# The branch for crowded expert groups placed ahead of the rounding of the last rows

**Profile.** How to read it: one execution, slowest core, us unless ns; L and a number is a source line. 1 busy time by engine, 2 the same in 40 slices (tenths; PEclk the granted TensorE clock), 3 DMA queues, 4 the chain that set the end, 5 groups by cost and what they waited for, 6 DMA issues and landing times.

```text
span 2162.5 us, 45013 instructions
## 1 busy us (share of the span) xinstructions
PE 2007.7 (93%) x18880; PEld 1401.7 (65%) x18881; DVE 1335.3 (62%) x2625; ACT 1027.7 (48%) x1779; POOL 246.4 (11%) x363
## 2 busy tenths in 40 slices
PE   6999999899998999899899999998999999989996
PEld 3666666557775675687665666776566666646774
DVE  2666666448895341789722326898666666538896
ACT  3344344227773340676523315766444444327774
POOL 1422222110001000100010001000322232100000
PEclk9999999999999999999999999999999999999999
DMA  9244333257885244788632356888311121125880
GB/s 396 90 160 149 123 131 136 107 184 284 287 315 190 98 169 158 263 305 302 225 109 101 117 198 232 300 304 293 113 53 66 46 70 46 46 81 188 282 308 31
DMA packets 56911, 381.21 MB, mean 176 GB/s; under 512 B 6400, under 2 KB 10624, under 8 KB 12144
## 3 DMA queue, kind: packets, MB, share of 16 engines
q1 hardware_dynamic: 51696, 373.00, 48.3%
q10 hardware_dynamic: 4608, 4.20, 0.6%
q0 software_dynamic: 384, 0.89, 0.1%
HBM read 373.96 MB, written 4.10 MB: 175 GB/s over the span
## 4 chain that ended last, share of the span: by engine, by line
PE 74%; DVE 16%; ACT 5%; issue 3%; DMA 1%; DVEq 0%; SPq 0%; ACTq 0%
PE ps L851 15%; DVE e_wlo L2857 7%; PE ps L1515 5%; PE ps L1519 5%; PE ps L1518 5%; PE ps L801 4%; PE ps L777 4%; PE ps L757 4%; PE ps L1304 3%; PE ps L992 3%; DVE bufx L2876 3%; PE ps L812 2%; PE ps L1471 2%; ACT e_whi L1722 2%; PE ps L1404 2%
## 5 line engine op out<-in xcount | busy, mean ns | idle before, releaser
L2857 DVE TENSOR_TENSOR e_wlo<-ring,e_whi 128x1024 fp32r<-128x1024 f32 x384 | 455.0, 1220 | 70.1 <-ACT e_whi L1722 68.6
L1722 ACT ACTIVATE e_whi<-ring 128x1024 fp32r<-128x1024 f32 x384 | 402.5, 1060 | 114.7 <-PE ps L1519 111.9
L851 PE MATMUL ps<-bufh,ring 128*128 128x384 f32 x1024 | 390.2, 503 | 2.0 <-ACT scratch L1722 0.6
L1515 PE MATMUL ps<-e_whi,e_hs 128*128 128x512 f32 x512 | 211.1, 412 | 35.7 <-DVE e_wlo L2857 32.5
L851 PEld LDWEIGHTS ps<-bufh,ring 128*128 128x128 f32 x1024 | 176.2, 190 | 92.6 <-issue 16.4
L1722 ACT ACTIVATE scratch<-ps 128x384 f32<-128x384 f32 (+6 forms) x311 | 109.1, 368 | 214.3 <-PE ps L851 53.0
L1519 PE MATMUL ps<-e_whi,e_hs 128*128 128x512 f32 x512 | 200.7, 392 | 0.0
L1518 PE MATMUL ps<-e_wlo,e_hs 128*128 128x512 f32 x512 | 200.1, 391 | 0.0
L2994 POOL TENSOR_SCALAR bufx<-bufo,x_gb 128x384 f32<-128x384 f32 x56 | 37.6, 686 | 1065.8 <-DVE bufo L2294 1065.8
L1515 PEld LDWEIGHTS ps<-e_whi,e_hs 128*128 128x128 f32 x512 | 96.2, 188 | 77.6 <-ACT e_whi L1722 52.2
L2389 DVE SCALAR_TENSOR_TENSOR scratch<-scratch,par 128x386 f32<-128x386 f32 x192 | 128.4, 669 | 4.8
(11 more groups left out here) (311 smaller groups left out, 3416.1 us busy)
## 6 DMA issues: line engine op xcount, KB each, us to landing
ring<-in_moe SPq DMA_DIRECT2D x192, 1024.0 KB, 4.9
ring<-in_w_ada SPq DMA_DIRECT2D x96, 1024.0 KB, 5.5
ring<-in_gdn_w_in SPq DMA_DIRECT2D x32, 1024.0 KB, 6.9
ring<-in_gdn_w_out SPq DMA_DIRECT2D x8, 1024.0 KB, 5.0
ring<-in_gqa_w_in SPq DMA_DIRECT2D x6, 1024.0 KB, 5.0
ring<-in_gqa_w_out SPq DMA_DIRECT2D x4, 1024.0 KB, 6.9
ring<-in_mla_w_out SPq DMA_DIRECT2D x4, 1024.0 KB, 8.1
ring<-in_mla_w_in SPq DMA_DIRECT2D x3, 1024.0 KB, 5.0
```

What stands on the lines that cost most here:

```text
L851: last = mm(ps[:, head_bank(n, m), 0:T], w[:, m % 2, kt, :], bufh[:, kt, :], start=(kt == 0), stop=(kt == KT - 1))
L1515: first = mm(out, parts[0], whi, start=start, stop=False)
L1722: return op(out, in_, ACT.Copy, **kw)
L2857: return tt_(e_wlo[:, b, :], w, e_whi[:, b, :].bitcast(F32), ALU.subtract)
```

**Starting point.**

| what | before |
|---|---|
| median of 3 runs | 2161.22 us (2159.14 to 2164.48) |
| profiled execution: its own time | 2164.33 us |
| profiled execution: span | 2162.5 us |
| TensorE (PE) busy | 2007.7 us, 93% |
| VectorE (DVE) busy | 1335.3 us, 62% |
| ScalarE (ACT) busy | 1027.7 us, 48% |
| granted TensorE clock, mean | 0.978 |
| `split_low` (line 2857) | 384 instructions, 1220 ns each |

**Computes.**

```python
def _moe(h, router_w, router_b, w_gate, w_up, w_down):
    ...
    best_group = jnp.argmax(group_score, axis=-1)          # one of 4 groups of 4 experts for each token
    ...
    combine = jnp.einsum("tk,tke->te", w, jax.nn.one_hot(e_idx, N_EXPERTS, dtype=jnp.float32)).astype(h.dtype)
    hid = jax.nn.silu(jnp.einsum("td,edf->tef", t, w_gate)) * jnp.einsum("td,edf->tef", t, w_up)
    out = jnp.einsum("tef,efd->td", hid * combine[..., None], w_down)
    return out.reshape(B, N, D)
```

**Patch.** The branch on `crowded` is moved ahead of the rounding, scatter and additions of the last group, and these stand in both arms. The flag is loaded ahead of the last expert's down products on TensorE, and behind the last hidden transpose on ScalarE and VectorE. The other arm's semaphore increments now come behind the scatter or the additions.

```diff
-            def crowded_blocks(l, comb):
-
-                pe.wait_ge(flags_ready, l + 1)
-                crowded = pe.value_load(flags[0:1, 0, 2:3], min_val=0, max_val=1)
+            def last_scatter(l):
+
+                for q in range(4):
+                    scatter_piece(F, NG * l + NG - 1, q, e_put[:, (NG - 1) % 2, :], (6, 0, 1, 2), (NG * l + NG - 1) * KT)
+
+            def last_group(l, comb, crowded):
+
                 with pe.If(crowded > 0):
-                    pe.wait_ge(F["yhi"], 2 * NG * (l + 1))
-                    pe.wait_ge(F["ylo"], 2 * NG * (l + 1))
-                    pe.wait_ge(F["sc_ev"], KT * (NG * (l + 1) - 1))
+                    last_scatter(l)
+                    pe.wait_ge(F["sc_ev"], KT * NG * (l + 1))
...
                 with pe.Else():
+                    last_scatter(l)
                     pe.sem_inc(X["ga"], BLOCKS * 5)
...
                         pe.wait_ge(F["tlo"], n + 1)
+                        if j == NG - 1 and e == EPG - 1:
+                            pe.wait_ge(flags_ready, l + 1)
+                            crowded = pe.value_load(flags[0:1, 0, 2:3], min_val=0, max_val=1)
...
-                    else:
+                    elif j < NG - 1:
                         n = NG * l + j
                         if e == 0:
-                            if j == NG - 1:
-                                crowded_blocks(l, comb)
                             pe.wait_ge(F["ga_ev"], 16 * l + 16)
...
+                last_group(l, comb, crowded)
...
-                    elif kind == "y":
+                    elif kind == "y" and j < NG - 1:
                         y_high(F, before + MOE_PIECE_OF["D", j, e, 1] + 1)
-                act.wait_ge(flags_ready, l + 1)
-                crowded = act.value_load(flags[0:1, 0, 2:3], min_val=0, max_val=1)
+                    if kind == "t" and (j, e) == (NG - 1, EPG - 1):
+                        act.wait_ge(flags_ready, l + 1)
+                        crowded = act.value_load(flags[0:1, 0, 2:3], min_val=0, max_val=1)
                 with act.If(crowded > 0):
+                    y_high(F, MOE_PIECES * (l + 1) + SPLITS)
...
                 with act.Else():
+                    y_high(F, MOE_PIECES * (l + 1) + SPLITS)
...
-            def crowded_blocks(l):
-
-                crowded = dve.value_load(flags[0:1, 0, 2:3], min_val=0, max_val=1)
+            def last_additions(l):
+
+                y_low(F, NG * l + NG - 1)
+                dve.wait_ge(F["sc_ev"], KT * (NG * l + NG - 1))
+                for q in range(4):
+                    scattered(F, l, NG * l + NG - 1, q, (6, 0, 1, 2))
+
+            def last_group(l, crowded):
+
                 before_all = (v.base, v.n)
                 with dve.If(crowded > 0):
+                    last_additions(l)
...
                 with dve.Else():
+                    last_additions(l)
                     dve.sem_inc(chain_v, v.n - before_all[1])
...
-                    elif kind == "s":
-                        if e == 0 and j == NG - 1:
-                            crowded_blocks(l)
+                    elif kind == "s" and j < NG - 1:
...
+                    if kind == "t" and (j, e) == (NG - 1, EPG - 1):
+                        dve.wait_ge(flags_ready, l + 1)
+                        crowded = dve.value_load(flags[0:1, 0, 2:3], min_val=0, max_val=1)
+                last_group(l, crowded)
```

More of the change, by code:

```diff
@@ L1689, in moe @@
                             down(F, MOE_PIECES * l + p, p, e, k)
-                    else:
+                    elif j < NG - 1:
                         n = NG * l + j
                         if e == 0:
-                            if j == NG - 1:
-                                crowded_blocks(l, comb)
                             pe.wait_ge(F["ga_ev"], 16 * l + 16)
-                        scatter_piece(F, n, e, e_put[:, j % 2, :], (6, 0, 1, 2) if j == NG - 1 else (5, 6),
-                                      n * KT if n else None)
+                        scatter_piece(F, n, e, e_put[:, j % 2, :], (5, 6), n * KT if n else None)
+                last_group(l, comb, crowded)
             for S in (F, X):
@@ L2944, in moe @@
                         hidden_low(F, n, e)
-                    elif kind == "y":
+                    elif kind == "y" and j < NG - 1:
                         y_low(F, NG * l + j)
-                    elif kind == "s":
-                        if e == 0 and j == NG - 1:
-                            crowded_blocks(l)
+                    elif kind == "s" and j < NG - 1:
                         if e == 0 and l + j:
                             dve.wait_ge(F["sc_ev"], KT * (NG * l + j))
-                        scattered(F, l, NG * l + j, e, (6, 0, 1, 2) if j == NG - 1 else (5, 6))
+                        scattered(F, l, NG * l + j, e, (5, 6))
                         if e == 3 and j < 2:
                             put_back(j + 2)
+                    if kind == "t" and (j, e) == (NG - 1, EPG - 1):
+                        dve.wait_ge(flags_ready, l + 1)
+                        crowded = dve.value_load(flags[0:1, 0, 2:3], min_val=0, max_val=1)
+                last_group(l, crowded)
             dve.wait_ge(params_in, 16)
```

**Effect.** New time over old: 0.9968, so close to no change.

| what | before | after |
|---|---|---|
| median | 2160.77 us (2156.43 to 2165.13, 14 runs) | 2153.4 us (2147.86 to 2159.44, 14 runs) |
| ratio to the kernel before | | 0.9968, 95% interval 0.9956 to 0.9981 |
| profiled execution: its own time | 2164.33 us | 2155.3 us |
| profiled execution: span | 2162.5 us | 2153.5 us |
| granted TensorE clock, mean | 0.978 | 0.978 |

The kernel is 0.32% faster, 6.9 us by the ratio (4.1 to 9.5). The forecast was 2155.7 us.

A forecast was written before the change was run, and what follows sets the result against it. The prediction took TensorE, held up by its own sequencer before each layer's last scatter, as the bound. 9.5 - 3.2 - 0.8 = 5.5 us gained gave 2155.7 us, 8 times in 10 between 2149.5 and 2162.5.

The forecast's parts named there:

- The branch and what belongs to it lie on the path.: Layer 0's end: TensorE's flag load, branch and four semaphore increments delay the scatter from 665.62 to 669.15, 3.5 us.
- TensorE idles 15.1 us before the scatter, 5.6 us are needed, so at most 9.5 us can go.: Before the last scatters of four layers: TensorE idles 15.1 us, rounding needs 5.6, so at most 9.5 us can go.
- VectorE's flag load stands on the chain and costs 0.8 us a layer, 3.2 us in all.: VectorE's load between the last hidden rows' low part and the additions, without a gap: 0.8 us each, 3.2 us lost.
- TensorE's branch ends 0.2 us late, 0.8 us in all.: TensorE's branch, begun at its last matmul, may end 0.2 us after the rounding: 0.8 us more lost.
- VectorE branches in the idle time after its last split.: At each layer's end, VectorE's branch falls in idle time after its last split; no cost was put in the sum.
- The sum: Over four layers' ends: 9.5 us ceiling less 3.2 for the load and 0.8 for TensorE's late branch, 5.5 us gained.

**Why the prediction was right on the time and wrong on its terms.**

**Main cause.** The gain comes from the branches of TensorE and VectorE over the crowded code. Before the change, TensorE and VectorE each had three things to do ahead of the last additions of a layer: load the flag, branch over a long piece of code that isn't run with these inputs, and raise semaphores. The change starts the branch earlier on both and puts the increments behind. VectorE's branch stood behind the low part of the last rows, and its next instruction came 3.0, 4.0, 3.3 and 0.5 us after it; now it is issued ahead of the rounding. TensorE's branch was already running ahead of the rounding before the change (from 0.98 to 1.23 us ahead of it); it now starts 0.6 to 0.9 us earlier, since the load is out of its way, and some 0.6 us of increments a layer went behind the scatter. The first of the last additions came 22.56 us after the start of the rounding before the change, summed over four layers, and 12.22 us after it; 9.90 us of that arrive at the layer norms in the traces, and the timed gain is 6.9 us (4.1 to 9.5).

That the branch over this code is the long part was shown by emptying the crowded code on all engines while load and branch stayed where the change put them: TensorE's branch instruction lasted 0.21 to 0.37 us instead of 3.4 to 3.9 us, the additions began at 8.47 us in sum, and the kernel took 2149.59 us (2153.4 us with the change as it is).

**"The branch and what belongs to it lie on the path."** Right in kind. The "issue" of 2.92 us in layer 0 is gone from the chain. But the prediction read the 3.5 us between the first half of the low part and the scatter of layer 0 (665.62 to 669.15) as the time of load, branch and increments together. In the trace TensorE's load began at 662.46 and its branch ran from 663.32 to 668.27, most of it beside the last down products and the rounding; only its end and the increments stood behind the low part.

**"TensorE idles 15.1 us before the scatter, 5.6 us are needed, so at most 9.5 us can go."** The wrong measure; of the steps this one failed most. What sets the layer's end is the start of VectorE's additions, and VectorE was itself behind its branch: in layers 1 and 2 before the change it began 3.14 and 2.66 us later than TensorE's first product. With the change on TensorE alone, TensorE's idle time fell to 7.9 us and the kernel didn't gain (ratio 1.0008, 0.9991 to 1.0025). In its trace the additions began 1.47 us earlier in sum; with the change on VectorE alone they began 4.10 us earlier (ratio 0.9982, 0.9961 to 1.0003). The whole change gives 10.34 us there, far more than 1.47 and 4.10: each engine alone only hands the wait to the other. These three figures are of single traces; the times by themselves are too close to show it. ScalarE, which is changed only in the whole, began the rounding 0.04 us after the last down product in every layer before and after, so it has no part in them. What could go was 14.09 us (22.56 less the 8.47 us of the run without the crowded code), not 9.5.

**"VectorE's flag load stands on the chain and costs 0.8 us a layer, 3.2 us in all."** Wrong: it cost nothing in that place. From the low part of the last hidden rows to the rounding it is 5.99 to 6.03 us in all four layers, before the change without the load in between and after it with it. The size was about right: the load's instructions take 0.5 to 0.8 us of VectorE's queue, but they ran beside work that VectorE still had under way. Where nothing hides a load it does cost: with only the three loads moved, TensorE's branch began 0.64 to 0.89 us earlier in each layer and its first scatter product came 3.9 us earlier over the four. That hardly reached the additions, since VectorE was still behind its branch, and the ratio was 1.0007 (0.9989 to 1.0025).

**"TensorE's branch ends 0.2 us late, 0.8 us in all."** The sum is about right, the layers are not: in layers 2 and 3 the first product came 1.23 us behind the low part's start where 0.79 us was enough, 0.88 us together, and in layers 0 and 1 TensorE's branch was hidden by the late low part. With the change on TensorE alone, where nothing hid it, it ended 0.34 to 0.62 us late in each layer, 2.05 us in all.

**"VectorE branches in the idle time after its last split."** The idle time is too short, and the sum had no term for it. The trace records the branch some 2 us ahead of the end of the last split, and still the wait reached past the rounding. The low part started 1.09, 1.40, 0.39 and 0.01 us late, 2.89 us in all. Between the end of the last split and the low part lay 3.76, 4.08 and 3.03 us in the first three layers, where 2.66 us was there to hide in.

**The sum.** It was 9.5 - 3.2 - 0.8 = 5.5 us. With the measured terms it is 14.09 - 0 - 0.88 - 2.89 = 10.3 us at the additions, of which the times show 6.9. A ceiling 4.6 us too low and a load that was charged 3.2 us for nothing were partly made up by the 2.9 us of VectorE's branch that were forgotten. That the time of 2153.4 us lies in the range, 2.3 us from the forecast, is partly luck: errors that offset each other in part, and a timed gain smaller than that of the layer ends.

**What stays open.** The timed gain is some 3 us smaller than the 9.90 us of the layer ends, and its interval ends at 9.5 us. The run without the crowded code shows the same: 14.09 us at the additions, 10.2 us by its ratio. In six traces of the six kernels the stage up to layer 0's first layer norm took 467.9 to 473.4 us and layer 3's DeltaNet stage 410.4 to 417.0 us, with no order that follows the kernels; single traces can't say whether part of the gain is given back there. How ScalarE's share of the change acts by itself was not tried; in the traces its next needed work, the copy of the layer norm's first sums, waited 5.2 to 7.1 us for TensorE before and after. No run varied the length of the crowded code or moved it elsewhere.

The Trainium skill, "Runtime: NRT & Kernel Launch", section "Instruction fetch mechanics", says that a taken branch to code outside the two pages held near the engine waits for a fetch of the target page. The traces agree with that: the delays are there with the crowded code between the arms and absent without it. That the wait is a fetch was not measured. The Trainium skill, "Advanced Engine Details and Errata", section "Control Flow Timing", gives about 108 ns for a compare-and-branch; by that figure the four branches of an engine would cost under half a microsecond, an estimate from the page. The records of TensorE differ: with the crowded code taken out its four branches lasted 0.21 to 0.37 us each, 1.16 us together, and with it 3.4 to 3.9 us each. The measured durations decide.

**What to carry to other kernels.**

Skipping an arm that isn't needed is still a jump, and over the long arm of this kernel the jump took 3.4 to 4.9 us on TensorE and 2.9 to 4.1 us on VectorE in three of four layers, as far as nothing hid it. Start such a branch on each engine while that engine waits, or keep the rarely needed arm short; placing it elsewhere in the program is an idea that was not tried here. Before adding up an engine's idle time, look at which engine starts the next stage and what released it: if two engines branch side by side, moving one gives little, and the gain of both is more than the sum. A register load of a value that had long been ready cost nothing that can be seen in a dense stretch of VectorE work, but 0.6 to 0.9 us a layer in front of TensorE's branch: put it where it can run beside work that the engine already has.

**What the runs showed of the hardware.**

The length of the wait for a far branch varied between layers of one execution: VectorE's low part was late by 1.40 us in layer 1 and by nothing in layer 3, and TensorE idled 4.88 us in layer 0 but 3.61 us in layer 3 before the change. One suspect is the traffic on the DMA queues: of the stretches behind the last rounding, that of layer 3 has almost no transfers. Windows of the kernel after (us, busy time and instructions of PE, PEld, DVE, ACT and POOL, granted clock, DMA share, GB/s):

```profile
660.32:671.00 10.68, 7.52 (x34) 3.59 (x34) 6.58 (x18) 3.06 (x5) 0.00 (x0) 1.00 0.24 91
1056.38:1067.00 10.62, 7.13 (x33) 3.57 (x34) 6.58 (x18) 3.06 (x5) 0.00 (x0) 1.00 0.22 90
1498.03:1508.50 10.47, 7.64 (x34) 4.91 (x34) 6.58 (x18) 3.06 (x5) 0.00 (x0) 0.84 0.26 99
2123.66:2134.00 10.34, 7.79 (x34) 5.26 (x34) 6.59 (x19) 3.06 (x5) 0.00 (x0) 0.83 0.01 2
```

TensorE's own records speak against it: in these four layers its branch lasted 3.57, 3.41, 3.93 and 3.56 us, no shorter in layer 3. On VectorE it is layer 3 that stands out in every kernel in which the length can be read: with the branch behind the low part, the next instruction came 3.0, 4.0 and 3.3 us after it in layers 0 to 2 before the change and 0.53 us in layer 3, and likewise 0.53 us in layer 3 with only the loads moved or with the change on TensorE alone. Each layer's code is a copy of its own in another place of the program, which could be the difference; no run tested it.

The two engines also differ in when the wait begins. TensorE's branch ran beside products that were still queued: in the changed kernel it began 1.9 us ahead of the rounding. VectorE's next instruction came 2.9 to 4.1 us after the end of the engine's last instruction ahead of the branch, in layers 0 to 2 of all five kernels with the crowded code, whether the branch had been recorded 2 us ahead of that end or 0.1 us behind it.

TensorE's granted clock was low in some of these stretches, before the change and after it. The same stretches of layers 0 and 1 in the kernel before:

```profile
664.30:677.20 12.90, 7.47 (x33) 5.20 (x34) 6.58 (x18) 3.06 (x5) 0.00 (x0) 0.87 0.21 79
1062.66:1075.00 12.34, 7.82 (x31) 5.43 (x32) 6.58 (x18) 2.57 (x4) 0.00 (x0) 0.60 0.22 82
```

There the scatter's first products took 0.52 us each, at 1.2 GHz, behind 4.9 and 3.4 us of idle TensorE; after the change those of layers 0 and 1 took 0.34 us, at 2.4 GHz, behind 2.6 and 2.9 us. The four layers together show no such order: over the 4.5 us from the first product on, the granted clock was 0.62, 0.50, 0.63 and 1.00 before and 1.00, 1.00, 0.62 and 0.62 after, and layer 3 kept the full clock behind 3.61 us of idle TensorE before and lost it behind 1.90 us after. The low clock cost little, since the additions (5.29 us in every kernel) are slower than either: in layer 0 the first addition stood 1.12 us behind the first product instead of 0.69 us.
